# A hybrid decoder layer in fp32: the last chunk's two up groups side by side, and the next quarter's input tiles loaded together

## The diff under test

The eighth chunk's order goes from U7.0 D6.0 U7.1 D6.1 D7.0 D7.1 to U7.0 U7.1 D6.0 D6.1 D7.0 D7.1. The unit numbered UNITS-5, which was D6.0, is now U7.1. All four loads of the next quarter's tiles are issued in the middle of ScalarE's step for it, between its parts of the next unit's weights. Before, tiles 0 and 1 were loaded at the end of D6.0's step and tiles 2 and 3 two units later. Tiles 2 and 3 move from `wide` to the first 2048 columns of `t_plain`, where the activation sum T1 was, and wait for the third product of U7.1. The squares, whose output nobody reads, go to `kk` in place of `t_plain`. The place of the squares, the scaling and the transposes by unit number stays as it was.

```diff
-for _c in range(1, NC):
+for _c in range(1, NC - 1):
     MLP_ORDER += [(kind, _c - (kind == "D"), half) for half in range(2) for kind in "UD"]
-MLP_ORDER += [("D", NC - 1, 0), ("D", NC - 1, 1)]
+MLP_ORDER += [(kind, c, half) for kind, c in (("U", NC - 1), ("D", NC - 2), ("D", NC - 1)) for half in range(2)]
...
         def ahead_tile(j):
 
-            return PT[:, 2 * j:2 * j + 2, :].rearrange("p a b -> p (a b)") if j < 2 else xn_tile(j)
+            return PT[:, 2 * j:2 * j + 2, :].rearrange("p a b -> p (a b)") if j < 2 else t_plain[:, (j - 2) * D:(j - 1) * D]
...
             def load_ahead(q, j):
 
-                _, slot, _ = ahead(j)
                 if j < 2:
                     eng.wait_ge(f_split.sem, f_split.at(q - 1, 7 * N_SEVEN))
                 else:
-                    eng.wait_ge(u_split.sem, u_split.at(q - 1, u_before(1, NC)))
-                eng.dma_start(ahead_tile(j), x_prompt[0, bass.ds(q * TQ + j * P, P), :]).then_inc(nx_in[slot].sem, 16)
+                    eng.wait_ge(m_done.sem, m_done.at(q - 1, 7 * N_SEVEN - 4))
+                eng.dma_start(ahead_tile(j), x_prompt[0, bass.ds(q * TQ + j * P, P), :]).then_inc(nx_in[j // 2].sem, 16)
 
             def stats_ahead(q, b):
 
                 eng.wait_ge(m_done.sem, m_done.at(q, 0))
                 for j in (2 * b, 2 * b + 1):
-                    _, slot, _ = ahead(j)
-                    eng.wait_ge(nx_in[slot].sem, nx_in[slot].at(q, 16 * (j // 2 + 1)))
+
+                    eng.wait_ge(nx_in[b].sem, nx_in[b].at(q, 32))
                     eng.wait_ge(nx_ssq.sem, nx_ssq.at(q, j))
-                    eng.activation(spare(), ahead_tile(j), ACT.Square, accum_out=st[:, 224 + j:225 + j]).then_inc(nx_ssq.sem, 1)
+                    eng.activation(kk[:, :, P:P + TQ], ahead_tile(j).rearrange("p (r t) -> p r t", r=2), ACT.Square, accum_out=st[:, 224 + j:225 + j]).then_inc(nx_ssq.sem, 1)
...
                         next_part(0)
                         next_part(1)
+                        if u == UNITS - 5 and not last:
+                            for j in range(BLK):
+                                load_ahead(q + 1, j)
                         next_part(2)
                         next_part(3)
                         square_up(u, 0)
...
-                    if u == UNITS - 5 and not last:
-                        load_ahead(q + 1, 0)
-                        load_ahead(q + 1, 1)
                     if u == UNITS - 4 and not last:
                         stats_ahead(q + 1, 0)
                     if u == UNITS - 3 and not last:
                         high_ahead(q + 1, 0)
-                        load_ahead(q + 1, 2)
-                        load_ahead(q + 1, 3)
```

## What the kernel has to compute

```python
D_MODEL = 1024; SEQ = 2048; D_FF = 4 * D_MODEL      # prompt: (1, 2048, 1024) f32

def rmsnorm(x, g):
    y = x * lax.rsqrt(jnp.mean(x * x, axis=-1, keepdims=True) + EPS)
    return y * g

h = rmsnorm(x, norm_mix);  z = h @ W_in             # heads, attention, mLSTM -> mix
x = x + mix @ W_out
h = rmsnorm(x, norm_mlp)
u = jnp.maximum(jnp.einsum('btd,df->btf', h, w_up), 0)
x = x + jnp.einsum('btf,fd->btd', u * u, w_down)
y = rmsnorm(x, norm_final)
```

## Where the time went without the edit

| | |
|---|---|
| median of three runs | 2405.57 us (2405.1 to 2405.95) |
| profiled execution, its own time | 2403.98 us |
| span of the profile | 2402.2 us |
| PE busy (matmul) | 2319.7 us, 97% |
| DVE busy | 1666.6 us, 69% |
| ACT busy | 1104.4 us, 46% |
| share of the chain that ended last | PE 87%, DVE 8%, ACT 2%, issue 2% |
| mean granted TensorE clock | 0.986 |

### One profiled run, no edit

How to read it: one execution, slowest core, us unless ns; L and a number is a source line. 1 busy time by engine, 2 the same in 40 slices (tenths; PEclk the granted TensorE clock), 3 DMA queues, 4 the chain that set the end, 5 groups by cost and what they waited for, 6 DMA issues and landing times.

```text
span 2402.2 us, 37363 instructions
## 1 busy us (share of the span) xinstructions
PE 2319.7 (97%) x14430; PEld 2057.7 (86%) x14430; DVE 1666.6 (69%) x3597; ACT 1104.4 (46%) x2110; POOL 93.7 (4%) x161
## 2 busy tenths in 40 slices
PE   9999999998999999999899999999899999999998
PEld 8987889986897899887899788999778978898986
DVE  4578877766277877776445887777555688777775
ACT  4354544544345644444333564444433446443443
POOL 3000000000000000000000120000100000000000
PEclk9999999998999999999999999999899999999999
DMA  6212233333511233334421123333444112232322
GB/s 192 79 47 91 90 98 106 98 131 91 168 55 53 71 106 97 97 97 141 131 76 55 56 84 106 99 103 106 145 111 125 55 55 74 79 97 79 97 79 75
DMA packets 176652, 227.93 MB, mean 95 GB/s; under 512 B 15507, under 2 KB 126708, under 8 KB 176460
## 3 DMA queue, kind: packets, MB, share of 16 engines
q1 hardware_dynamic: 162636, 192.63, 25.7%
q10 hardware_dynamic: 6448, 19.40, 2.2%
q0 software_dynamic: 7392, 13.52, 2.1%
HBM read 214.13 MB, written 12.60 MB: 94 GB/s over the span
## 4 chain that ended last, share of the span: by engine, by line
PE 87%; DVE 8%; ACT 2%; issue 2%; DMA 0%; ACTq 0%; DVEq 0%
PE ps L2475 18%; PE ps L2477 18%; PE ps L2476 18%; PE ps L2992 7%; PE ps L2993 7%; PE ps L2994 7%; PE ps L2486 2%; PE ps L2620 2%; PE ps L2600 1%; PE ps L2528 1%; DVE a_lo L1460 1%; PE ps L2609 1%; PE ps L2666 1%; PE ps L2669 1%; DVE w_lo L1421 1%
## 5 line engine op out<-in xcount | busy, mean ns | idle before, releaser
L2477 PE MATMUL ps<-w_hi,u_all 128*128 128x512 f32 x1024 | 405.5, 396 | 0.0
L2475 PE MATMUL ps<-w_hi,u_all 128*128 128x512 f32 x1024 | 404.9, 395 | 0.0
L2476 PE MATMUL ps<-w_lo,u_all 128*128 128x512 f32 x1024 | 401.9, 392 | 0.0
L1460 DVE TENSOR_TENSOR x<-x,ps 128x512 f32<-128x512 f32 (+1 forms) x288 | 197.1, 685 | 181.4 <-PE ps L2477 163.7
L866 ACT ACTIVATE w_hi<-PT 128x512 fp32r<-128x512 f32 x224 | 128.3, 620 | 340.5 <-PE ps L2477 237.1
L2475 PE MATMUL ps<-w_hi,a_hi 128*128 128x290 f32 (+1 forms) x768 | 262.3, 342 | 1.3 <-DVE x L1460 0.9
L2992 PE MATMUL ps<-a_hi,w_hi 128*128 128x256 f32 (+1 forms) x896 | 255.8, 285 | 1.4 <-DVE wide L1460 1.4
L2993 PE MATMUL ps<-a_lo,w_hi 128*128 128x256 f32 (+1 forms) x896 | 256.1, 286 | 0.0
L2994 PE MATMUL ps<-a_hi,w_lo 128*128 128x256 f32 (+1 forms) x896 | 255.6, 285 | 0.0
L2476 PE MATMUL ps<-w_lo,a_hi 128*128 128x290 f32 (+1 forms) x768 | 252.9, 329 | 0.0
L2477 PE MATMUL ps<-w_hi,a_lo 128*128 128x290 f32 (+1 forms) x768 | 252.7, 329 | 0.0
(11 more groups left out here) (427 smaller groups left out, 4930.0 us busy)
## 6 DMA issues: line engine op xcount, KB each, us to landing
w_raw<-in_w_up_dram SPq DMA_DIRECT2D x128, 512.0 KB, 4.0
w_raw<-in_w_down_dram SPq DMA_DIRECT2D x128, 512.0 KB, 3.4
w_raw<-in_w_out_dram SPq DMA_DIRECT2D x32, 512.0 KB, 3.5
w_raw<-in_w_in_dram SPq DMA_DIRECT2D x24, 580.0 KB, 5.0
w_raw<-in_w_in_dram SPq DMA_DIRECT2D x22, 512.0 KB, 3.8
w_raw<-in_w_in_dram SPq DMA_DIRECT2D x32, 256.0 KB, 2.9
x<-in_x_prompt_dram ACTq DMA_DIRECT2D x9, 512.0 KB, 6.2
bias<-bias_rows POOLq DMA_DIRECT2D x32, 128.0 KB, 2.6
```

The costliest lines, as they stand in the source:

```text
L1460: return eng.tensor_tensor(out, a, b, op)
L2475: eng.matmul(out, lh, rh, start=(k == ks[0]), stop=False)
L2476: eng.matmul(out, lh, rl, start=False, stop=False)
L2477: ins = eng.matmul(out, ll, rh, start=False, stop=(k == last))
```

## On the chip

The kernel now needs 0.59% less time.

The changed kernel takes 2390.32 us (median of four, 2388.84 to 2393.57) against 2405.34 us (2403.41 to 2405.95): a ratio of 0.9941, with a 95% interval of 0.9924 to 0.9958. The profiled execution has a span of 2387.1 us against 2402.2 us, and a mean granted clock of 0.992 against 0.986.

What follows compares the result with a forecast made beforehand. TensorE was taken to bound the kernel, idling at three quarter boundaries. 3 x (3.0 us wait + 0.9 us clock) - 4 x 1.0 us stall = 7.7 us, so 2405.6 becomes 2398 us, range 2393.5 to 2403.5.

Steps and rivals of the forecast that it cites:

- The forecast of the first wait: Ahead of D6.1, the wait for scaled tiles 0 and 1 falls from 5.7 to 2.7 us, 3.0 us less per boundary.
- the clock's term: Behind the first wait, the clock averages 0.83 instead of 0.66 over 10 us, counted as 0.9 us gained per boundary.
- the added stall: In U7.1, directly after U7.0, the sixth product waits for its first addition, about 1 us in all four quarters.
- The feared overload of VectorE and of the ring: Weight forms of two adjacent up groups overload VectorE and the nine-slot ring: 4 us lost per quarter, 2410 us; slower had 0.08.
- The earlier loads remove nothing: Loading tiles 2 and 3 earlier takes nothing off the path.

## Review

### Why the time fell by 15 us where 7.6 us was forecast

The main cause is the order. TensorE waits three times at each of the three boundaries between quarters: the first wait, ahead of the transposes of the next quarter's tiles 0 and 1, the second, ahead of those of tiles 2 and 3, and one at the quarter's end. With the last chunk's two up groups together, a whole down group lies between the second of them (U7.1) and the first transposes, so the squares of tiles 0 and 1 and U7.1's last addition are over before TensorE asks, and the first wait falls from 5.7 to 2.8 us at each boundary. The order alone, on the kernel before, took 2391.6 us against 2404.1; the earlier loads of tiles 2 and 3 and their new memory alone took 2403.7. The gain has two parts: 9.0 us of shorter waits, and some 7 us from the granted clock, which no longer falls at several of the waits.

**The forecast of the first wait held.** It was to become a copy of the second wait, 2.7 us, because the scaling still stands behind the last down tile's addition. Over the kernel it went from 17.3 to 8.3 us, the 9.0 us forecast. Its account of why the wait was long was not complete: besides the squares, it named no part for U7.1's last addition, which stood behind the scaling on VectorE until 542.5 us and ended the wait.

**The first step that failed is the clock's term: 2.7 us forecast, some 7 to 8 measured.** The forecast read two windows, 0.66 behind the long wait and 0.83 behind the short one, took 0.9 us of their difference for each boundary, and left all other falls where they were. The 0.9 us was a fair price for a fall that stays and gets shorter: at the first boundary the fall at the first wait cost 2.6 us before and 1.7 after. What it left out is that falls can go away whole. At the first waits the cost fell from 7.4 to 3.2 us, as one of the three falls was gone; at the second waits, whose length of 2.7 us did not change, it fell from 6.1 to 1.5 us, as two of three were gone; at the quarter's end it stayed at 7.1 and 7.0. These costs, taken as busy time times (1 - clock), are estimates; two further ways give the size of the whole term. The measured 15.0 us less 9.0 us of waits, plus 0.9 us of stall, leaves 6.9 us. And with TensorE kept busy by spare matmuls in all its boundary waits the kernel before lost 15.8 us (2404.1 to 2388.3) and the changed kernel 8.0 us (2390.3 to 2382.3), 7.8 us apart.

Which falls go is not explained. The order alone left the same waits as the full change, to 0.1 us, and its trace kept the falls at all three first waits and at two of the second (16.7 us of cost in all, against 13.4 and, before, 22.2). So part of the split above is that of one execution. That the clock is granted more on the whole is no accident of one execution: its mean was 0.986 to 0.988 in all thirteen runs of the kernel before, and 0.990 to 0.992 in all four of the changed kernel.

The Trainium skill, "TensorE: Matmul & The Clock Gate", Part 1, states that the engine's clock is throttled by default and released by recent activity, and that the phase of this check runs free, so that the same kernel is hit differently from run to run. The traces agree: waits of the same 2.7 to 2.8 us were followed by a fall at some boundaries and not at others, and of the changed kernel's four runs the two at a mean clock of 0.992 took 2388.8 and 2389.0 us, the two at 0.990 took 2391.7 and 2393.6.

**The second step that failed is the added stall: 4 us forecast, 0.9 us measured.** U7.1's sixth product was to wait 1 us for its first addition, in each of the four quarters. The wait exists: in the first quarter TensorE's next matmul starts 0.4 us behind the last one, where the ones before come 0.12 us apart.

```profile
523.10 0.28 PE L2991 MATMUL ps<-a_hi,w_lo 128*128 128x256 f32 x1
523.50 0.39 PE L2989 MATMUL ps<-a_hi,w_hi 128*128 128x256 f32 x1
```

That is a stall of 0.3 us. The second and third quarters show the same 0.3 us, and in the last quarter there is none: there the two kernels stay 15.0 us apart from the early MLP to the end. The chain of work that the forecast named was right, but how long it runs against the products ahead was estimated without a row that shows it. The feared overload of VectorE and of the ring by two adjacent up groups (4 us in each quarter) did not come.

**The earlier loads remove nothing,** as forecast: by themselves they gave a ratio of 1.000 [0.9991, 1.001]. With the new order they are slack: without them the second tile's square waited 0.8 us for its load and still ended 1.5 us before VectorE took up the sums.

Together: 9.0 us of waits, less 0.9 us of stall, plus some 7 us of clock, for 15.0 us measured. With TensorE kept busy in both kernels, 6.0 us of difference remained by the medians and 7.8 us by their boundaries in the traces.

### What to carry to other kernels

At a phase boundary where TensorE waits on a short chain of other engines, put one group of its work that needs nothing new between the last producer and the chain's consumer; reordering units did here what earlier loads did not. Price a wait with the clock behind it: here 9.0 us of waits taken away brought 15.0 us, and spare matmuls in the waits that stayed brought 8 us more. Let the range hold the case that a fall goes away whole (1.5 to 3.1 us each here), also at a wait that the change does not touch. An extra stall that comes out as the small difference of two long chains should go into the range, not into the sum.

### What the runs showed of the hardware

- Adding 43 idle-time fp32 matmuls at each of three boundaries made the kernel before 15.8 us faster. Nineteen of them, which the trace counts as 38 instructions, took 4.41 us at the full level.
- Sixteen fp32 transposes took 3.65 us at the lower clock level and 1.94 us at the higher one.
- At waits of 2.7 to 2.8 us the clock fell at some boundaries and not at others: three of three before, three of six in the changed kernel, five of six with the order alone. At the 4.9 us wait at the quarter's end, and at the 5.7 us wait, where they were left idle, it fell every time in the profiled executions. With spare matmuls, which left 0.9 to 1.5 us of each wait, it fell at none of them.
- Falls also came away from the boundaries, at places that differ from kernel to kernel (234, 802, 1388, 1786 and 2004 us). The one of the changed kernel at 1786 us followed no wait: between 1770 and 1800 us TensorE waited 0.2 us in all, and just before the fall, from 1780.7 to 1787.1 us, it ran matmuls of 129 and then 32 columns. The kernel before ran the same ones without a fall.
